# A second attention block: values ahead of a rope, a norm around a maximum, a turn inside a column product, a later GpSimd sum

## The diff under test

In the feed-forward of the second block the three engines' steps of the mean square move from behind the first weight half to behind the second, and GpSimd starts its sum only when VectorE has split the second half's weights. The dense feed-forward of the first block keeps its order (its name has one part, so `len(s) > 1` is false). In the attention, VectorE's `value(5)` and `turned(6)` move ahead of the maximum-attention rope (`moba`); the differential norm is cut in two, its gain ahead of `top(9)` and its inverse root behind it, both ahead of the memory heads' turned copies; and TensorE makes `turn(1)` after six products of the next column product, with the bank range switched before the product.

```diff
--- before.py
+++ after.py
@@ -788,7 +788,7 @@
                 for half in range(2):
                     out = self.bank(p, (*s, "gu"[half], r), self.dve, (*s, "scaled", "gu"[half], r))
                     self.pe_two(p, (*s, r, half), out, x, x_ready, (*s, "gu"[half], r), r == 0 and half == 0)
-                    if r == 0 and half == 0:
+                    if r == 0 and half == (len(s) > 1):
                         p.span = (0, 4)
                         self.pe_total(p, total)
                         p.span = (4, 8)
@@ -1170,8 +1170,8 @@
                 for t in range(2):
                     self.bank(p, ("in", l, k, t), (self.act, self.dve)[t], ("in", l, k, t))
             outs = [self.ps(("in", l, k, t)) for t in range(2)]
+            p.span = (4, 8)
             self.pe_tm_half(p, ("in", l, k), ("in", l, k, half), half, W_IN[k][1], outs, self.X8, x_ready, k == "mla", ts, between)
-            p.span = (4, 8)
 
         quads = self.quads(l)
         score, turn, value = (lambda n, f=f: f(p, s, n, quads[n]) for f in (self.pe_scores, self.pe_exp_turn, self.pe_values))
@@ -1205,8 +1205,7 @@
         score(1)
         columns("diff_v", 1, other)
         value(0)
-        turn(1)
-        columns("moba_qk", 0, first)
+        columns("moba_qk", 0, first, lambda t, c: turn(1) if c == 1 else None)
         score(2)
         columns("moba_qk", 0, other)
         value(1)
@@ -2953,12 +2952,14 @@
         v.own()
         v.ts((s, "ms", "sub"), ss, ss, 1.0 / 64, ALU.mult, EPS, ALU.add)
 
-    def dve_sub_norm(self, v, s, l):
-        md = self.g4(self.mixed["diff"], 0, 256, 64)
+    def dve_sub_gain(self, v, s, l):
         lam0 = 0.8 - 0.6 * math.exp(-0.3 * l)
         m8 = self.mixed["diff"].rearrange("p t (g d) -> p (t g) d", d=64)
         v.stt(None, m8, m8, 1.0 - lam0, self.row("diff_sub_norm_2", 64 * l, 64).unsqueeze(1).broadcast_to([128, 8, 64]),
               ALU.mult, ALU.mult)
+
+    def dve_sub_norm(self, v, s, l):
+        md = self.g4(self.mixed["diff"], 0, 256, 64)
         v.own()
         v.wait_ge(*self.pool.of(("pow", (s, "sub"))))
         v.tt((s, "sub"), md, md, self.heads("sub").broadcast_to([128, 2, 4, 64]), ALU.mult)
@@ -3172,9 +3173,9 @@
         top(6)
         self.dve_out_turned(v, s, "fox")
         blocks("in", l, "mem_q", 0)
-        self.dve_rope_norm(v, s, l, "moba", 64, 1)
         value(5)
         turned(6)
+        self.dve_rope_norm(v, s, l, "moba", 64, 1)
         top(7)
         blocks("in", l, "mem_q", 1)
         v.wait_ge(*self.pool.of(("pow", (s, "mem_k"))))
@@ -3191,9 +3192,10 @@
         value(7)
         self.dve_sub_squares(v, s)
         turned(8)
+        self.dve_sub_gain(v, s, l)
         top(9)
+        self.dve_sub_norm(v, s, l)
         self.dve_turned(v, s, l, "mem")
-        self.dve_sub_norm(v, s, l)
         v.wait_ge(*self.pool.of(("pow", (s, "mem_q"))))
         v.ts((s, "scales", "mem_q"), self.sums["mem_q"], self.sums["mem_q"], 0.125, ALU.mult)
         final_norm(2)
@@ -3378,6 +3380,7 @@
         self.pool_power(g, "m2", self.scm, ("m2", "mean"))
         for l in range(2):
             self.pool_second(g, l)
+            g.wait_ge(*self.dve.of(("w_lo", self.index["ffn2", l, 0, 1])))
             self.pool_total(g, ("ffn2", l))
 
 
```

## The program it belongs to

```python
xn = _rms_norm(x, attn_norm[l])
h = xn @ w_in[l]
cq, ckv, kr, fox_qkv, fox_f, moba_qkv, diff_qkv, mem_q = jnp.split(h, split_at, axis=-1)
...   # o_a: latent heads (mla); o_b: heads with a decay (fox)
q_c = _rope(_rms_norm(q_c, moba_q_norm[l]), cos_c, sin_c)
k_c = _rope(_rms_norm(k_c, moba_k_norm[l]), cos_c, sin_c)
o_c = _moba_attention(q_c, k_c, v_c, HEAD_DIM ** -0.5)
...
o_d = _diff_causal_attention(q_d[0], q_d[1], k_d[0], k_d[1], _heads(dv, N_HEADS_GROUP),
                             lam, DIFF_QK_DIM ** -0.5)
o_d = _rms_norm(o_d, diff_sub_norm[l]) * (1.0 - lam_init)
...
o_e = _memory_attention(q_e, _rms_norm(k_e, mem_k_norm[l]), v_e, HEAD_DIM ** -0.5)
x = x + mixed @ w_o[l]          # mixed: the five groups side by side
xn = _rms_norm(x, ffn_norm[l])
gate = _causal_dwconv(xn @ ffn_w_gate[l], ffn_conv_w[l], ffn_conv_b[l])
x = x + (jax.nn.silu(gate) * (xn @ ffn_w_up[l])) @ ffn_w_down[l]
```

## Where the time went without the edit

| | before |
|---|---|
| median of 3 runs | 2356.55 us |
| lowest to highest | 2355.45 to 2358.48 us |
| the profiled execution | 2359.11 us, span 2357.3 us |
| TensorE busy | 2317.6 us (98%) |
| VectorE busy | 1793.2 us (76%) |
| ScalarE busy | 1369.0 us (58%) |
| GpSimd busy | 119.1 us (5%) |
| mean granted TensorE clock | 0.997 |

### One profiled run, no edit

How to read it: one execution, slowest core, us unless ns; L and a number is a source line. 1 busy time by engine, 2 the same in 40 slices (tenths; PEclk the granted TensorE clock), 3 DMA queues, 4 the chain that set the end, 5 groups by cost and what they waited for, 6 DMA issues and landing times.

```text
span 2357.3 us, 33667 instructions
## 1 busy us (share of the span) xinstructions
PE 2317.6 (98%) x14460; PEld 2075.1 (88%) x14460; DVE 1793.2 (76%) x1833; ACT 1369.0 (58%) x1354; POOL 119.1 (5%) x94
## 2 busy tenths in 40 slices
PE   9999999999999999999999999999999999999999
PEld 8989999788988888888888888888889999889999
DVE  6856557775788888888888888888777777767766
ACT  5445445364577677767777767766555444655342
POOL 2001000001100000000000000000310000301000
PEclk9999999999999999999999999999999999999999
DMA  8645465453499999999999999998434564433553
GB/s 269 199 143 170 152 213 168 149 198 121 158 365 348 348 351 348 349 346 343 348 372 333 363 348 351 351 341 302 130 117 127 195 197 161 134 121 120 183 176 108
DMA packets 309786, 566.89 MB, mean 240 GB/s; under 512 B 12482, under 2 KB 137697, under 8 KB 309504
## 3 DMA queue, kind: packets, MB, share of 16 engines
q1 hardware_dynamic: 304848, 559.34, 68.2%
q10 hardware_dynamic: 4784, 5.35, 0.7%
HBM read 563.60 MB, written 1.05 MB: 240 GB/s over the span
## 4 chain that ended last, share of the span: by engine, by line
PE 82%; DVE 8%; DMA 5%; ACT 4%; issue 0%; POOL 0%; ACTq 0%; SPq 0%; DVEq 0%; POOLq 0%
PE bank L1043 21%; PE bank L825 15%; PE bank L1061 10%; PE bank L665 8%; PE bank L809 7%; PE bank L653 6%; PE bank L253 5%; DMA raw<-in_od_moe_gu 4%; DVE wL L205 4%; ACT wH L234 2%; PE bank L677 2%; PE bank L639 2%; PE bank L1413 2%; DVE arena L205 1%; PE bank L1360 1%; DVE small L217 1%
## 5 line engine op out<-in xcount | busy, mean ns | idle before, releaser
L205 DVE TENSOR_TENSOR wL<-raw,wH 128x2048 fp32r<-128x2048 f32 (+4 forms) x550 | 1214.8, 2217 | 339.5 <-ACT wH L234 337.3
L234 ACT ACTIVATE wH<-raw 128x2048 fp32r<-128x2048 f32 (+4 forms) x550 | 1015.5, 1849 | 474.4 <-DMA raw<-in_od_moe_gu 104.9
L1043 PE MATMUL bank<-wH,ra 128*128 128x512 f32 x1792 | 577.7, 393 | 4.7 <-DVE wL L205 4.2
L1043 PEld LDWEIGHTS bank<-wH,ra 128*128 128x128 f32 x1792 | 336.4, 188 | 77.7 <-DVE wL L205 4.4
L825 PE MATMUL bank<-ra,wH 128*128 128x256 f32 x2112 | 382.4, 283 | 2.7 <-DVE arena L226 2.7
L1043 PE MATMUL bank<-wL,ra 128*128 128x512 f32 x896 | 348.8, 389 | 0.0
L825 PEld LDWEIGHTS bank<-ra,wH 128*128 128x128 f32 x2112 | 329.5, 192 | 4.5 <-DVE arena L226 3.5
L825 PE MATMUL bank<-ra,wL 128*128 128x256 f32 x1056 | 298.8, 283 | 0.0
L1061 PE MATMUL bank<-wH,ra 128*128 128x512 f32 x896 | 287.1, 391 | 0.0
L665 PE MATMUL bank<-wH,ra 128*128 128x512 f32 (+2 forms) x800 | 223.7, 357 | 0.5 <-DVE ra L208 0.5
L825 PEld LDWEIGHTS bank<-ra,wL 128*128 128x128 f32 x1056 | 202.7, 192 | 0.0
(11 more groups left out here) (214 smaller groups left out, 2554.4 us busy)
## 6 DMA issues: line engine op xcount, KB each, us to landing
raw<-in_od_moe_gu SPq DMA_DIRECT2D x224, 1024.0 KB, 6.7
raw<-in_od_moe_down SPq DMA_DIRECT2D x112, 1024.0 KB, 6.8
raw<-in_ev_ffn_gu SPq DMA_DIRECT2D x22, 1024.0 KB, 5.1
raw<-in_ffn_w_gate SPq DMA_DIRECT2D x22, 1024.0 KB, 5.5
raw<-in_ffn_w_up SPq DMA_DIRECT2D x22, 1024.0 KB, 5.4
raw<-in_ffn_w_down SPq DMA_DIRECT2D x22, 1024.0 KB, 5.0
raw<-in_xa_wkv SPq DMA_DIRECT2D x16, 1024.0 KB, 5.3
raw<-in_od_pw_w SPq DMA_DIRECT2D x12, 1024.0 KB, 5.0
```

Of the source, the lines that this page charges most:

```text
L205: self.op.tensor_tensor(out, a, b, op).then_inc(*self.sig.up(name))
L234: self.op.activation(out, a, ACT.Copy, **kw).then_inc(*self.sig.up(name))
L1043: m = p.op.matmul(out[:, :], a, b, start=half == 0 and c == 0 and i == 0, stop=half == 1 and c == 3 and i == 2)
```

## Measured

About level: a run takes 0.17% less time than it did.

The changed kernel takes 2352.72 us (median of 12 runs, 2349.04 to 2357.09) against 2356.93 us before (12 runs beside them, 2352.32 to 2360.24). The ratio is 0.9983 with a 95% interval of 0.9976 to 0.9991: it is faster, by 4.2 us in the medians, a small gain that the interval still keeps apart from none; 10.6 us were forecast (2356.55 - 2346.0).

A forecast was written before the change was run, and what follows sets the result against it. TensorE, busy for 98% of the span, was taken to bound the kernel. The terms 5.8 + 2.3 + 2.0 + 2.7 = 12.8 us, less a fifth, gave 2346 us, in a range from 2340.5 to 2353.

The forecast's parts named there:

- The forecast's first reading: Second block, two layers: some 14 us of TensorE's idle time was put on lines that the diff touches.
- The feed-forward sum: Second-block feed-forward: GpSimd's sum runs behind the weight split, four VectorE products shorten, the 2.7 us wait before the second half goes.
- the inverse root at the first down product: Feed-forward: it comes later for the first hidden pair; in the slow case it opens a wait over 2 us per layer.
- Values ahead of the rope: Attention: fifth value first frees a bank, ending the score products' 2.0 us wait per layer; net 5.8 us, both layers, with clock.
- The give-back: Attention: the later rope costs about 0.8 us per layer, at the turn of the maximum queries and the seventh turn.
- The clock: Attention, behind the score products' wait: without the gap no fall of the granted clock, saving 0.5 and 1.2 us of TensorE time.
- The turn inside the column product: Attention: it covers TensorE's wait on ScalarE's exponentials; half of 4.0 us, 2.0 us, counted as gain.
- The differential norm: Attention: placed ahead of the memory turn, it removes the 2.3 us wait of the diff turn.

## Afterwards

### Why the forecast had the side right and more than twice the size

The kernel became 4.2 us faster (ratio 0.9983, interval 0.9976 to 0.9991); 10.6 were forecast, from 12.8 of single terms. The time itself, 2352.72 us, lies 0.3 us inside the slow end of the range that was given (2340.5 to 2353); with one of four terms wrong in sign, that is luck. In the traces the second block shrank from 710.87 to 704.90 us, 6.0 us: the attention gave 7.5 and the feed-forward took 1.5 back. The main cause of the gain is the attention's shorter waits and the clock that held behind them; the main cause of the shortfall is the feed-forward, forecast at 2.7 us gained, where TensorE exchanged a wait of 1.3 us per layer for one of 2.0. (The forecast's first reading, some 14 us of waits on the touched lines, is 13.0 when its four rows are added; the sum uses 11.0 of them and does not rest on it.)

**The feed-forward sum: wrong in sign.** In the feed-forward GpSimd adds up squares, TensorE averages the total, and VectorE splits weights meanwhile. The change averages one weight half later and holds GpSimd's sum until VectorE has split the second half. The forecast had the 2.7 us wait before that half (1.3 per layer) go, put no price on where the sum would now run and end, and looked for danger only in the inverse root at the first down product. The old wait did go: VectorE's four products fell from 3.20 to 1.67 us. But TensorE itself runs the averaging product in the middle of its column products, and now waited 2.0 us per layer there for the sum. The step that failed is the unpriced end of GpSimd's sum. Held until that split, it starts at 1799.43 us and runs beside the next two splits, and two of its sums take 3.29 and 3.23 us. With VectorE kept off until the sum was done, the four sums took 4.97 us instead of 8.87 and that wait was gone, which shows that the splits at its side were its cause; only 0.75 of the 2.0 us stayed won, as the splits that were put off were then missed (0.72 us before a later pair of products, 0.26 before the first down product). With the feed-forward part undone alone each layer's feed-forward went from 193.1 back to 192.4 us; with it done alone, from 192.4 to 193.1. Without the hold on GpSimd the averaging product waited no more, but the wait before the second half was 1.77 us and the feed-forward, at a full clock, took 193.0: the hold moved a wait rather than removing one. So 0.63 of the 0.76 us that a layer lost came with the averaging product's later place alone, where it no longer fills part of that wait, and none of the arrangements tried beat the 192.4 us of the kernel before.

The Trainium skill's page "SBUF — State Buffer", section "Who interferes with whom", says that a VectorE instruction with two SBUF inputs contends with a GpSimd instruction that reads SBUF, over shared ports that are an exclusive lock, and that the order of issue decides which of them waits. The trace agrees: both slow sums started behind a running split and ended 1.16 us after its end, near the 1.29 us that a sum takes alone. So the collision was not removed by the hold, only turned round: before the change VectorE lost the time (3.20 us for four products instead of 1.67), now GpSimd did, and TensorE needs both.

**Values ahead of the rope: mechanism right, give-back and clock mis-sized.** VectorE's fifth value was taken ahead of the maximum-attention rope, to empty a bank sooner. The 2.0 us wait of the score products on that bank went in both layers, as forecast. The give-back was put at 0.8 us per layer and measured 1.54, on another product than the two that were named: the sixth value product needs the bank of the seventh scores, ScalarE empties that bank only after VectorE has taken their maximum, and VectorE does this behind the moved rope. By waits the move is worth 0.46 us per layer, not 1.2. With the rope put back alone, the second layer's attention took 0.76 us more at a full clock, as the sixth value product there waited 0.40 us besides.

**The clock: a likely effect taken as a certain one.** The forecast counted up to 1.7 us per layer for the fall of the clock behind that wait. In the two traces it was worth nearly that: 3.70 and 3.78 us less per attention, of which waits account for 2.24 (1.11 for the turn, 0.46 for the rope, 0.66 for the norm), which leaves 1.5 per layer. Where one and the same stage ran with a fall in one trace and without in another, the difference was 1.51 to 1.63 us. But a pair of traces is one draw. Over the seven kernels traced (the one before, the changed one, and five with parts of the change undone or altered), the clock fell behind the 2.0 us score wait in 5 of 6 layers, and behind the 1.54 us value wait in 2 of 8. At 1.5 us for a fall that is, as an estimate, 1.5 x 2 x (5/6 - 2/8) = 1.75 us for both layers instead of 3.0, which takes the 6.0 us of the traces to about 4.7, near the 4.2 of the medians; so few layers do not settle the two shares.

**The turn inside the column product: right.** TensorE now makes an early turn (transpose) in the middle of a column product. It was forecast at 2.0 us; the waits of 0.85 and 0.26 us per layer are gone, 2.2 in all. **The differential norm: half right.** VectorE finishes this norm ahead of other copies, so that TensorE can turn its result sooner. 2.3 us were forecast; the wait fell from 1.14 to 0.48 us per layer, 1.3 in all. The rest fits the bank of the ninth scores, which ScalarE empties at 1761.82 us, just ahead of the product at 1761.96; the profile names VectorE's copy of the memory heads, which ends at 1761.96, and no run separated the two.

Set against the forecast, the terms in the traces are 3.9 instead of 5.8 (rope and clock), 1.3 instead of 2.3 (norm), 2.2 instead of 2.0 (turn) and -1.5 instead of 2.7 (feed-forward).

### What to carry to other kernels

When an engine's work is moved away from one neighbour, ask what runs beside it in its new place and when its result is due there, first of all by an engine that works in a fixed order. Where banks are handed out in turn, a value taken earlier frees one bank and a maximum taken later holds another: price the order by the next product that needs each bank. A gain that rests on the granted clock should be weighted by how often the clock falls, and a change of some 4 us in a kernel whose runs spread over 8 is settled by stages of the trace and by many runs.

### What the runs showed of the hardware

The clock fell behind TensorE waits as short as 1.54 us, to means of 0.66 to 0.98 over stretches of 5 us. In the kernel before it stood at 0.50, the level of 1.2 GHz, from 1744 to 1747 us, and at 1.00, the level of 2.4 GHz, before 1743 and from 1748 on. It did not always fall behind the same wait: 1.54 us before a value product cost the clock in 2 layers of 8, 1.77 us before a second weight half in 1 of 2, 2.0 us before a score product in 5 of 6, and 2.0 us before the averaging product, which stands between 256-column products, in none of 6. GpSimd's sum and VectorE's split, both reading SBUF, did not share the loss: a sum of 1.29 us alone took 3.29 and 3.23 us behind a running split, while the split kept its 2.29.
